# Two-layer hybrid backbone on eight cores: low weight parts all on VectorE in layer 0, modulation products dealt out anew, two stretches reordered

**Profile.** The page is one execution under the profiler, slowest core; times in us unless marked ns, Lnnn a source line. Parts: engine busy times, 40 slices in busy tenths (PEclk is TensorE's granted clock), DMA queues, the critical chain, the costliest instruction groups (busy, mean ns, idle before and its releaser), DMA issues.

```text
span 726.7 us, 9823 instructions; the slowest of 8 cores (721.4 to 726.7 us)
## 1 busy us (share of the span) xinstructions
PE 700.4 (96%) x3670; PEld 588.4 (81%) x3670; DVE 465.2 (64%) x777; ACT 270.5 (37%) x456; POOL 98.8 (14%) x82
## 2 busy tenths in 40 slices
PE   9689999999999799999999999999999999999994
PEld 5578999999999699999999999999998688643342
DVE  4569999999969976778757875775642443320002
ACT  5323323243535512553245424554342542221110
POOL 0002433313002200220012100220010310000000
PEclk9899999999999899999999999999999999999998
DMA  8998777888527766466658996833278941599991
GB/s 241 325 316 279 201 217 224 263 225 247 176 73 206 207 191 199 133 190 202 200 178 252 273 289 200 254 124 119 84 223 297 287 133 45 168 327 336 321 327 67
DMA packets 42958, 156.61 MB, mean 216 GB/s; under 512 B 4768, under 2 KB 5152, under 8 KB 42784
## 3 DMA queue, kind: packets, MB, share of 16 engines
q1 hardware_dynamic: 42768, 155.24, 69.9%
q0 software_dynamic: 144, 0.75, 0.3%
HBM read 155.71 MB, written 0.26 MB: 215 GB/s over the span
## 4 chain that ended last, share of the span: by engine, by line
PE 82%; DVE 6%; DMA 5%; SPq 4%; issue 1%; ACT 1%; POOL 0%; DVEq 0%; ACTq 0%
PE ps L754 62%; PE ps L793 7%; PE ps L775 5%; DVE ada_products L1158 3%; SPq L534 3%; DMA raw_w<-wts 3%; DMA ada_tiles<-adas 2%; PE ps L799 2%; DVE w_lo L1144 1%; PE ps L667 1%; PE ps L867 1%; PE ps L698 1%; PE ps L851 1%; SPq L519 1%; PE ps L857 0%
## 5 line engine op out<-in xcount | busy, mean ns | idle before, releaser
L1158 DVE CUSTOM_DVE_ANT_0 ada_products<-ada_tiles,silu_rows 128x1024 f32<-128x1024 f32 x128 | 184.2, 1439 | 5.1 <-DMA ada_tiles<-adas 2.3
L754 PE MATMUL ps<-h_hi,w_hi 128*128 128x442 f32 (+1 forms) x480 | 175.4, 368 | 0.1
L754 PE MATMUL ps<-h_hi,w_lo 128*128 128x442 f32 (+1 forms) x480 | 174.3, 366 | 0.0
L754 PE MATMUL ps<-h_lo,w_hi 128*128 128x442 f32 (+1 forms) x480 | 173.9, 365 | 0.0
L925 ACT ACTIVATE w_hi<-raw_own 128x1024 fp32r<-128x1024 f32 x105 | 109.6, 1051 | 117.5 <-PE ps L754 108.5
L1144 DVE TENSOR_TENSOR w_lo<-raw_own,w_hi 128x1024 fp32r<-128x1024 f32 (+2 forms) x105 | 128.0, 1221 | 16.2 <-ACT w_hi L925 15.7
L754 PE MATMUL ps<-g_hi,w_hi 128*128 128x440 f32 x320 | 117.4, 367 | 2.9 <-ACT g_hi L1005 2.9
L754 PE MATMUL ps<-g_lo,w_hi 128*128 128x440 f32 x320 | 116.8, 365 | 1.7 <-POOL g_lo L591 1.7
L754 PE MATMUL ps<-g_hi,w_lo 128*128 128x440 f32 x320 | 117.0, 366 | 0.0
L754 PEld LDWEIGHTS ps<-h_hi,w_hi 128*128 128x128 f32 x480 | 90.3, 189 | 8.5 <-issue 1.5
L754 PEld LDWEIGHTS ps<-h_lo,w_hi 128*128 128x128 f32 x480 | 90.5, 189 | 7.2
(11 more groups left out here) (189 smaller groups left out, 679.5 us busy)
## 6 DMA issues: line engine op xcount, KB each, us to landing
raw_own<-wts SPq DMA_DIRECT2D x120, 512.0 KB, 5.6
ada_tiles<-adas SPq DMA_DIRECT2D x80, 512.0 KB, 5.1
ada_pe<-adas SPq DMA_DIRECT2D x16, 512.0 KB, 18.4
raw_w<-wts SPq DMA_DIRECT2D x16, 512.0 KB, 19.4
raw_h<-wts SPq DMA_DIRECT2D x14, 512.0 KB, 16.5
raw_ada<-wts SPq DMA_DIRECT2D x12, 512.0 KB, 9.4
raw_g<-wts SPq DMA_DIRECT2D x9, 512.0 KB, 12.8
raw_x<-wts SPq DMA_DIRECT2D x9, 512.0 KB, 17.3
```

Source lines behind the costliest of these rows:

```text
L754: mm = pe.matmul(dst[:, 0:tok], narrow(split, u)[:, k, :], act_[:, k, 0:tok], start=(k == 0 and pass_ == 0), stop=(k == KT - 1 and pass_ = ...
L1158: dve.tensor_tensor_reduce(JUNK[:, :], AR[:, n % ADA_SLOTS, :], CB[:, cond, :], 1.0, 0.0, ALU.mult, ALU.add, ACC[:, cond, tile:tile + 1]). ...
```

**Timings so far.**

| what (page of the slowest core) | value |
|---|---|
| median of 3 runs | 729.11 us |
| the profiled execution's own time | 728.63 us |
| its span (the slowest core; cores 721.4 to 726.7) | 726.7 us |
| busy: TensorE, VectorE, ScalarE, GpSimd | 700.4, 465.2, 270.5, 98.8 us |
| fused products on VectorE, 128 | 184.2 us, mean 1439 ns; idle ahead of them 5.1 us, of which 2.3 for the DMA of their tiles |
| low parts on VectorE, 105 | 128.0 us, mean 1221 ns |
| low parts on GpSimd, 21 (18 of them of 320 columns between 62 and 201 us) | 30.2 us, mean 1440 ns |
| DMA | 156.61 MB, mean 216 GB/s |

**Task.**

```python
D_MODEL, SEQ, CTX_LEN, DEPTH, D_FF = 1024, 512, 256, 2, 4096      # all float32
def ada_terms(cond, w, b):                      # w: 1024 x 6144 in each layer, conditions c and c_ctx
    return jnp.split((jax.nn.silu(cond) @ w + b)[..., None, :], 6, axis=-1)
def modulate(h, shift, scale): return h * (1.0 + scale) + shift
# layer 0 (latent and context tokens)
b_gate, c_gate, v = jnp.split(modulate(rmsnorm(x, g1), sh1, sc1) @ w_in, 3, axis=-1)
x = x + gt1 * ((b_gate * depthwise_conv_centred(c_gate * v, w_conv)) @ w_out)
x = x + gt2 * (jnp.square(jax.nn.relu(modulate(rmsnorm(x, g2), sh2, sc2) @ w1)) @ w2)
# layer 1: neighbourhood attention (latent queries read latent and context keys and values)
q, k, v = split(h @ w_qkv);  x = x + gt1 * (attention(q, k, v, kc, vc, rpb) @ w_out)
x = x + gt2 * (squared relu MLP);  out = rmsnorm(x, final_g)
```

**Change tried.** VectorE makes the whole low part of every unit up to the end of V; GpSimd keeps 384 columns of the K units. In the MLP of layer 0 one fused product goes with each `w1` unit and two with each `w2` unit (80 in all, as before: there were two with each of the first eight units, then 2, 1, 1 in turn); the modulation terms of the last gate of layer 0 are made final tile by tile. In the start, the first product on VectorE moves from behind block 5 to behind block 6; on TensorE the products of units 0 and 1 with block 0 go ahead of the terms of block 1, and matmuls of ones ("warm") are put between. In the Q stage the transposes of V's second half move from between the Q units to behind the first K unit, and the sums of Q get other banks.

```diff
-START_STEPS = [("hi", 0, (0,)), ("hi", 0, (1,)), ("sums", 1), ("lo", 0, (0,)), ("terms", 2), ("hi", 1, (0, 1)), ("sums", 2),
-               ("lo", 1, (0,)), ...
+START_STEPS = [("warm", 2), ("hi", 0, (0,)), ("hi", 0, (1,)), ("lo", 0, (0,)), ("terms", 1), ("warm", 1), ("sums", 1),
+               ("warm", 1), ("terms", 2), ("hi", 1, (0, 1)), ("sums", 2), ("lo", 1, (0,)), ...
 def split_columns(u):
-    if u < FIRST:
-        return 0
-    if u < U_CONV_OUT:
-        return 320
     if u < U_Q:
         return 0
     return 384
 def ada_per_unit(u):
     ...
-    if u < U_MLP0 + KT:
-        return 2
     if u < U_V - KT:
-        return 2 if u % 3 == 0 else 1
+        return 1 if (u - U_MLP0) % (2 * KT) < KT else 2
     return 0
 def schedule():
     ...
-    ev.append(("unit", U_Q))
-    for p in range(4, PAIRS):
-        ev += [("unit", U_Q + p - 3), ("v_turn", p)]
-    ev += [("q_sum", 0)] + [("unit", u) for u in range(U_Q + 5, U_K + 1)] + [("q_sum", 1)]
+    ev += [("unit", u) for u in range(U_Q, U_Q + 5)] + [("q_sum", 0)]
+    ev += [("unit", u) for u in range(U_Q + 5, U_K + 1)] + [("v_turn", p) for p in range(4, PAIRS)] + [("q_sum", 1)]
     ...
-            use(("q_sum", ev[1]), "dve", 6 + ev[1])
+            use(("q_sum", ev[1]), "dve", ev[1])
             # TensorE, start
-                sums(0)
-                terms(1)
+                sums(0)
                 ...
+                    if what == "warm":
+                        pe.wait_ge(*freed(("ms", 0)))
+                        warm_up(k, 6)
             # VectorE, ada_product
-                    if tile >= 2 * KT and tile % KT == KT - 1:
-                        ada_group(tile // KT, ACC[:, :, tile - 7:tile + 1], ada_conds(tile))
+                    if tile // KT == 5:
+                        ada_group(tile, 1, ada_conds(tile))
+                    elif tile >= 2 * KT and tile % KT == KT - 1:
+                        ada_group(tile - 7, KT, ada_conds(tile))
             # VectorE, first_norm, behind block k
-                    for op in {KT - 3: (0,), KT - 2: (1,), KT - 1: (2, 3)}.get(k, ()):
+                    for op in {KT - 2: (0,), KT - 1: (1, 2, 3)}.get(k, ()):
                         ada_product(op)
             # VectorE, unit
-                        if u == U_MLP0 + KT:
+                        if i == 0:
                             dve.wait_ge(ada_set, groups_done[0])
```

More of the change, by code:

```diff
@@ L604, in _ @@
             pool.wait_ge(hq_done, 3)
-            pool.wait_ge(ada_set, len(ADA_TILES) // KT)
+            pool.wait_ge(ada_set, len(ADA_TILES) // KT + KT - 1)
             pool.tensor_tensor(HQ[:, :, :], HQ[:, :, :], free(ADA[:, 1, 0, 0:1], [[1, KT], [0, NQ]]), ALU.add).then_inc(hq_done, 1)
@@ L624, in start @@
                 claim(("inv", 0))
-                warm_up(4)
+                warm_up(4, 7)
                 pe.wait_ge(ones_set, 3)
@@ L673, in start @@
                     us = us[0] if us else range(FIRST)
-                    if what == "terms":
+                    if what == "warm":
+                        pe.wait_ge(*freed(("ms", 0)))
+                        warm_up(k, 6)
+                    elif what == "terms":
                         terms(k)
@@ L687, in start, with warm_up @@
                         products(k, WL, HH, us)
-            def warm_up(times):
+            def warm_up(times, b):
                 for _ in range(times):
-                    pe.matmul(PS[:, 7, :], ONES[:, :], free(ONES[:, 0:1], [[0, 4], [1, P]]), start=True, stop=True,
+                    pe.matmul(PS[:, b, :], ONES[:, :], free(ONES[:, 0:1], [[0, 4], [1, P]]), start=True, stop=True,
                               skip_group_check=True)
@@ L1162, in ada_product, with ada_group @@
                     dve.engine_nop().then_inc(ada_used, 1)
-                    if tile >= 2 * KT and tile % KT == KT - 1:
-                        ada_group(tile // KT, ACC[:, :, tile - 7:tile + 1], ada_conds(tile))
-            def ada_group(group, src, conds):
-                layer, col = divmod(group * KT, 48)
+                    if tile // KT == 5:
+                        ada_group(tile, 1, ada_conds(tile))
+                    elif tile >= 2 * KT and tile % KT == KT - 1:
+                        ada_group(tile - 7, KT, ada_conds(tile))
+            def ada_group(tile, count, conds):
+                layer, col = divmod(tile, 48)
                 for cond in conds:
-                    ins = dve.tensor_tensor(ADA[:, layer, cond, col:col + KT], src[:, cond, :],
-                                            PAR[:, PC_AB + group * KT:PC_AB + (group + 1) * KT], ALU.add)
+                    ins = dve.tensor_tensor(ADA[:, layer, cond, col:col + count], ACC[:, cond, tile:tile + count],
+                                            PAR[:, PC_AB + tile:PC_AB + tile + count], ALU.add)
                 ins.then_inc(ada_set, 1)
```

**After the run.** The edit cost 1.5% of the run time.

The changed kernel takes 739.58 us (median of 5, 738.61 to 768.85) against 729.11: the ratio is 1.0146, 95% interval 1.0128 to 1.0164. Measured again in a later series, beside fresh executions of the kernel before, it took 738.37 us against 727.06, ratio 1.0157 (1.0142 to 1.0171). It is 1.5% slower, where 718 us had been forecast. (A ratio leaves out executions in which one die, four of the cores, ends over 1% behind the other at a lower clock; with a slow pair of cores on each die, as in the profiled execution here, an execution counts.)

A forecast was written before the change was run, and what follows sets the result against it. The prediction took TensorE to bound the kernel, busy 700.4 of 726.7 us. It forecast 718 us (729.1 - 7 for the MLP of layer 0 - 4 for the start, convolution and Q stage 0), between 713.5 and 724.

The forecast's parts named there:

- Only its waits and its slow clock can be won back: Whole kernel: TensorE is the bound, busy 700.4 of 726.7 us, so a gain can come only from its waits and slow clock.
- Start, -4 us forecast: Start: moving VectorE's first product gives about 2.3 us, more full clock 1 us, products filling the ada_pe wait 1 us.
- MLP of layer 0, -7 us forecast: First eight MLP units: one product less in each ends TensorE's g_hi wait and slow clock, about 7 of 88 us.
- Convolution: VectorE gets lighter, TensorE does not wait for it: Convolution: 320 more columns cost VectorE 7.6 us over 20 units, products without GpSimd beside them get faster; TensorE gains 0.
- Q stage, 0 give or take 1: Q stage: fewer switches to transposes, but the sum of Q may wait for ScalarE's copy; 0, give or take 1 us.
- What is won earlier reaches the end: Last stage: its streamed weights are released by TensorE's steps, so earlier gains should reach the end; no size of its own.
- The strongest rival: Convolution: products stay slow, VectorE's lag reaches TensorE and the MLP, Q sum waits 2 us; about 731 us, no own chance.

**Why the prediction was wrong.**

The main cause of the 1.5%: the change moved a VectorE product of the start so that three of them stand in a row ahead of the low part of the fifth weight unit. TensorE waits 1.74 us for it at 58 us. In three traces with this wait (two of the changed kernel, one without its matmuls of ones) two of the four pairs of cores are granted 0.81 of the full clock from 4.3 to 5.2 us after TensorE has gone on, for 156 to 160 us; by the mean clocks, one to three pairs fell in each of the ten executions of the changed kernel. Each such core loses some 20 us, and the slowest core sets the time. With two of the products put behind that low part, and nothing else different, the kernel took 719.05 us, ratio 0.9893 (0.9879 to 0.9906), no pair low in four executions (low: a mean clock under 0.96 over the execution on both cores of a pair), where the changed kernel was low in five of five on that chip. That the order of these VectorE instructions brings the loss is shown; that it does so by way of the wait is argued from the traces. And it is not the only way: with the moved product put back alone there was no wait and no 0.81 at that place in the trace, but four of seven executions were low (median 739.63 us), the traced one from 564 us on, 5 to 6 us behind the new wait for ScalarE's copy of Q.

- **"Only its waits and its slow clock can be won back": the step that failed.** The forecast took a granted clock of 1.00 as given in dense stretches, whatever goes before them. It is the clock in the convolution that was lost, in a stretch that had been put down as 0. Core 1, which kept its clock, was 10.7 us faster than before; core 2 ended 21.1 us behind core 1 (737.1 against 716.0 us).
- **Start, -4 us forecast.** Too large: -2.3 us on a core that kept its clock. The waits for the high part of the normed data (2.5 us) went as foreseen, down to 0.2, and those for the modulation weights fell from 5.0 to 2.2; a new one of 1.7 us for the low part of the fifth unit took their place. The forecast did not follow through that the moved product adds to a queue of VectorE work ahead of a low part that TensorE needs next, and this wait is the one with the low clock behind it.
- **MLP of layer 0, -7 us forecast.** Right: -8.1 us. The waits of TensorE for the MLP's squared activations (g_hi 2.9 us, g_lo 1.7 us) went, and TensorE was busy, at full clock, in all of the 88 us from 212 to 300.
- **Convolution: VectorE gets lighter, TensorE does not wait for it.** Right: giving VectorE all columns made 30 low parts 6.0 us dearer and 43 products 8.3 us cheaper than with GpSimd's share put back. The Trainium skill, GPSIMD Engine Reference, section 1, says that GpSimd's SBUF interfaces are shared with VectorE, with contention when a VectorE instruction has two SBUF inputs; these numbers agree, with a mean of 1375 ns for a product without GpSimd's share and 1566 ns beside it.
- **Q stage, 0 give or take 1.** The wait for ScalarE's copy came (1.9 us), and from the first Q unit to the first hidden unit of the last MLP core 1 took 87.3 us instead of 86.4: +0.8 us. Behind the wait core 1 also ran at half clock for 3.4 us.
- **What is won earlier reaches the end.** Right on cores at full clock: 10.4 us at the norm ahead of V, 10.7 at the end.
- **The strongest rival** (VectorE's lag in the convolution, 731 us) named the wrong mechanism; TensorE was busy in all of the stretch from 66 to 198 us on every core.

The rest of the change holds its forecast: 7 us less than 729.1 is a ratio of 0.990, and with the start undone the kernel took 719.1 and 720.8 us on two chips (0.9905 and 0.9913).

Not settled is what exactly trips the lower clock. With TensorE's order put back but the three products still ahead, seven of eight executions were low with the same 1.74 us wait; without the matmuls of ones, with the same wait, two of four; with the kernel before and the new start alone, wait 2.3 us, four of ten; with the changed kernel and GpSimd making its share of the low parts again, wait 2.3 us, three of six. With the wait moved one unit later, and of unlike length on the cores (0.56 to 2.13 us), none of four. In no trace does a pair go to 0.81 of which a core has just fallen to half clock behind the wait, as most cores do behind the 2.3 us; but pairs that kept full clock through it often stayed at 1.00 too. Whether the length, the place, such a fall, or the cores setting out together counts was not tried, and with 4 to 10 executions of each kernel only the large differences are safe.

**What to carry to other kernels.**

In a kernel that is dense on all eight cores, read the granted clock core by core and over several executions before putting down a stretch as unchanged: a gain of some 8 us on four cores was turned into a loss of 10 us by the clock of the others. When work is moved on a helping engine, follow what it then stands ahead of; keep the operand that the main engine needs next in front of work that nothing waits for.

**What the runs showed of the hardware.**

- A third level of the clock. In the changed kernel core 2 is granted 0.81 for 156 us from 64.9 us on and core 7 for 158 us from 64.1 us; with the first product put back, core 4 for 159 us from 564 us on. On all 14 cores that show it in the traces it lasts 155.8 to 159.7 us. The Trainium skill, TensorE: Matmul & The Clock Gate, section "Seeing it yourself", tells of a peak-current limit that takes a die to 13/16 of the clock within 5 to 20 us of a third core's starting dense matmuls, and holds it while the load lasts. The level agrees, and the delay nearly (4.3 to 5.2 us behind the wait in front of the fifth unit). The extent and the end do not: here it takes pairs (2-3 and 6-7, one on each die) and ends at 221 us on core 2 with TensorE busy in all of the 30 us that follow, and in 33 of 35 executions the kernel before ran eight cores dense without it. A whole die is seen too, in one execution of the kernel before, whose cores 4 to 7 have mean clocks of 0.81 and end at 805 to 808 us.
- Which pair is hit differs between executions of one kernel: in five executions of the changed kernel on one chip cores 0-1 and 4-5, then 2-3 and 4-5, 0-1 and 6-7, 6-7 alone, 0-1 and 6-7.
- In the convolution a matmul of 456 columns starts 0.207 us behind the one before it at full clock and 0.234 us at 0.81 (medians of cores 1 and 2 between 70 and 150 us), a factor of 1.13, where the clock alone would give 1.23.
